# Value sums of the sample attention: from VectorE and GpSimd to TensorE, with the key sums' additions batched

## The diff under test

The value sums become matmuls: a slice of 128 columns of a page is the stationary operand, the probabilities of that slice's two heads are the two moving columns, and all 32 pages of a sample add into the same two columns of the PSUM bank `M1`. `sample_weights` picks for each half of the partitions the column of its own head. The key sums of a whole sample go to a larger `KTMP` and are added to `SCR` once per sample; the query row of a sample is copied to `M1`, from which VectorE's key products read it. SyncE reads the four page numbers of a group together, in one unrolled loop, and the load of `PW` moves behind the keys, into space that `KTMP` shares.

```diff
-        PW = sb("PW", [P, NW, P])
+        with nc.sbuf_tensor("PW", [P, NW, P], F32) as PW:
+            pass
+        KTMP = sb("KTMP", [P, 2, PAGES, HB])
...
-        def values_of(eng, multiply_add, pages_of, which, used, own):
...
-                own.link(multiply_add(v, v, prob.to_broadcast([P, n * HB, HD]), ALU.mult))
...
+            for g in range(GROUPS):
+                pages = pages_of(g)
...
+                elif g > 3:
+                    sp.wait_ge(v_used, g - 3)
+                for j in range(PG):
+                    page_in(a["cv"], pages[j], VSLOT[g % 4][:, j], v_loaded[g % 4])
...
-            def value_sum(b):
...
+            def values(g):
+
+                b, p0 = g // 8, (g % 8) * PG
+                if g == 0:
+                    pe.wait_ge(sprob, 1)
+                pe.wait_ge(v_loaded[g % 4], 16 * PG * (g // 4 + 1))
+                for j in range(PG):
+                    for c in range(NW):
+                        at = (b * NW + c) * 2
+                        mm = pe.matmul(M1[:, at:at + 2], VSLOT[g % 4][:, j, c * P:(c + 1) * P],
+                                       SCR[:, b, p0 + j, 2 * c:2 * c + 2], start=g + j + c == 0,
+                                       stop=g == GROUPS - 1 and j == PG - 1 and c == NW - 1)
+                mm.then_inc(v_used, 1)
...
+                k = item[1] * NB + item[2]
+                for g in range(VALUES[k - 1] if k else 0, VALUES[k]):
+                    values(g)
                 if len(late) == 2:
                     results(*late.pop(0))
...
-                    dve.wait_ge(qb_loaded, 16 * (b + 1))
+                    if g % 8 == 0:
+                        dve.wait_ge(qb_loaded, 16 * (b + 1))
+                        wait(dve, kd_mul, g)
+                        nc.vector.tensor_copy(M1[:], QB[:, b % 2]).then_inc(q_psum, 1)
+                        dve.wait_ge(q_psum, b + 1)
...
-                    TT(ring, ring, QB[:, b % 2:b % 2 + 1, :].to_broadcast([P, KD, NW * P]), ALU.mult
+                    TT(ring, ring, M1[:].rearrange("p (a f) -> p a f", a=1).to_broadcast([P, KD, NW * P]), ALU.mult
...
-                    TT(dst, dst, KTMP[:, q % 2], ALU.add).then_inc(k_added, 1)
+                    if g % 8 == 0:
+                        dve.wait_ge(kp_red, g)
+                        dve.wait_ge(kd_red, g)
+                        TT(SCR[:, b - 1], SCR[:, b - 1], KTMP[:, (b - 1) % 2], ALU.add).then_inc(k_added, 1)
...
                     h, step, k = attend(x)
-                    for g in range(VALUES[k - 1], VALUES[k]):
-                        values(g)
...
-            own = Own(pool, own_pool)
-            values = values_of(pool, TT, slice_of_pool, 1, v_used_pool, own)
-            for g in range(GROUPS):
-                values(g)
-            pool.wait_ge(v_used_dve, GROUPS)
+            pool.wait_ge(v_used, GROUPS)
```

More of the change, by code:

```diff
@@ L150 @@
 PT_ROUNDS = ROUNDS[-1]
-PAR_LOADS = 5
+PAR_LOADS = 4
 ACT_OUTS = 8
 KD = 2
-V_POOL = (2, 2)
 K_PLAN = {u: (4 if u < 9 else 3) for u in range(5, 24)}
@@ L244, in trunk @@
         TOT = sb("TOT", [P, 2, HB])
-        KTMP = sb("KTMP", [P, 2, PG, HB])
         MX = sb("MX", [P, B, HB])
@@ L298, in trunk @@
             HF[:, 1, s * PG * 512:(s + 1) * PG * 512].rearrange("p (g f) -> p g f", g=PG) for s in range(2)]
-        VACC = [[QB[:, 0], QB[:, 1]],
-                [HF[:, 0, s * 512:(s + 1) * 512] for s in range(2)]]
         CV = [KF[:, 0:CVW], KF[:, CVW:2 * CVW]]
@@ L355, in trunk @@
         tile_done = sem("tile_done")
-        v_used_dve = sem("v_used_dve")
-        v_used_pool = sem("v_used_pool")
+        v_used = sem("v_used")
+        pw_in = sem("pw_in")
+        q_psum = sem("q_psum")
         p_ready = sem("p_ready")
@@ L398, in trunk @@
         summed = sem("summed")
-        v_summed = sem("v_summed")
         att_in_lo = sem("att_in_lo")
@@ L530, in _ @@
             sp.dma_start(SELC[:], a["selc"]).then_inc(par_in, 16)
-            sp.dma_start(PW[:], a["pw"]).then_inc(par_in, 16)
             sp.dma_start(FPRM[:], a["fprm"][0]).then_inc(fpar_in, 16)
@@ L535, in bcast_row, with pages_of, page_in @@
                 return t[bass.ds(row, 1), :].to_broadcast([P, NW * P])
[L537 to L545, removed]
+            def pages_of(g):
+                return nc.values_load_multi_w_load_instructions(
+                    PT[0:1, g * PG:(g + 1) * PG], engines=(mybir.EngineType.SP,), min_val=0,
+                    max_val=a["ck"].shape[0] - 1,
+                    skip_runtime_bounds_check_because="the DMA that takes it checks it against the cache's bounds")[1]
+            def page_in(cache, page, dst, loaded):
+                sp.dma_start(dst, cache[bass.ds(page, 1)].rearrange("a p f -> (a p) f")).then_inc(loaded, 16)
             sp.wait_ge(qrow_sbuf, 1)
@@ L562, in _ @@
                     sp.dma_start(QB[:, b % 2], bcast_row(o["q_scr"], b)).then_inc(qb_loaded, 16)
[L563 to L578, removed]
+                pages = pages_of(g)
+                wait(sp, kd_red, g - 1)
+                for j in range(KD):
+                    page_in(a["ck"], pages[j], KDS[g % 2][:, j], kd_loaded[g % 2])
+                wait(sp, kp_red, g - 2)
+                for j in range(KD, PG):
+                    page_in(a["ck"], pages[j], KPS[g % 3][:, j - KD], kp_loaded[g % 3])
+            for g in range(GROUPS):
+                pages = pages_of(g)
+                if g < 2:
+                    sp.wait_ge(kd_red, GROUPS - 1 + g)
+                    sp.wait_ge(kp_red, GROUPS)
+                elif g == 2:
+                    sp.wait_ge(tile_done, T_IE + 24)
+                elif g > 3:
+                    sp.wait_ge(v_used, g - 3)
+                for j in range(PG):
+                    page_in(a["cv"], pages[j], VSLOT[g % 4][:, j], v_loaded[g % 4])
+                if g == 3:
+                    sp.wait_ge(k_added, B)
+                    sp.dma_start(PW[:], a["pw"]).then_inc(pw_in, 16)
+            sp.wait_ge(v_used, GROUPS)
             sp.wait_ge(p_ready, HB * NB)
@@ L832, in _ @@
             for x, item in enumerate(ORDER):
[L833 to L837, removed]
                 wait(pe, s_free[x % 2], x // 2)
@@ L853, in _ @@
                         turns(*late[1])
-                        value_sum(B - 1)
                         sample_sums()
@@ L864, in _ @@
                     turns(*late[-1])
+                k = item[1] * NB + item[2]
+                for g in range(VALUES[k - 1] if k else 0, VALUES[k]):
+                    values(g)
                 if len(late) == 2:
                     results(*late.pop(0))
-                late.append((item[1], BLOCKS[item[2]], item[1] * NB + item[2]))
+                late.append((item[1], BLOCKS[item[2]], k))
             pe.wait_ge(sfeat, 1)
@@ L944, in _ @@
                         t = T_PM[g]
+                        pe.wait_ge(pw_in, 16)
                         pe.wait_ge(pz_ready, g + 1)
@@ L1250, in attend @@
                     result(*late[1])
-                    act.wait_ge(v_summed, B)
                     conv_high(0)
@@ L1549, in key_group @@
                     key_sums(g - 1, KPS[(g - 1) % 3], KD, k_mul, kp_red)
[L1550 to L1553, removed]
-                    TT(dst, dst, KTMP[:, q % 2], ALU.add).then_inc(k_added, 1)
+                    if g % 8 == 0:
+                        dve.wait_ge(kp_red, g)
+                        dve.wait_ge(kd_red, g)
+                        TT(SCR[:, b - 1], SCR[:, b - 1], KTMP[:, (b - 1) % 2], ALU.add).then_inc(k_added, 1)
                 if g < GROUPS:
-                    wait(dve, k_added, g - 1)
+                    wait(dve, k_added, b - 1)
                     key_sums(g, KDS[slot], 0, kd_mul, kd_red)
@@ L1560, in key_sums @@
                 dve.wait_ge(multiplied, g + 1)
-                nc.vector.tensor_reduce(KTMP[:, g % 2, p0:p0 + 2].rearrange("p g h -> p (g h)"),
+                at = (g % 8) * PG + p0
+                nc.vector.tensor_reduce(KTMP[:, (g // 8) % 2, at:at + 2].rearrange("p g h -> p (g h)"),
                                         pages.rearrange("p g (h d) -> p (g h) d", d=HD),
@@ L1657, in _ @@
             key_group(GROUPS)
-            dve.wait_ge(k_added, GROUPS)
+            dve.wait_ge(k_added, B)
             nc.vector.tensor_reduce(MX[:], SCR[:].rearrange("p b g h -> p b h g"), AX.X, ALU.max).then_inc(smax_ready, 1)
@@ L1677, in sample_weights @@
                 dve.wait_ge(fin_psum, 1)
-                dve.wait_ge(v_summed, B)
                 for par in range(2):
@@ L1683, in sample_weights @@
                     own.link(nc.vector.tensor_copy(c4(3)[r], by_b(M1[r, 64:128].rearrange("p (b h) -> p b h", b=B))))
-                own.link(nc.vector.tensor_copy(c4(8), M1[:, 0:NW * B].rearrange("p (b c) -> p c b", b=B)))
+                    own.link(nc.vector.tensor_copy(c4(8)[r], by_b(M1[r, 0:64].rearrange("p (b h) -> p b h", b=B))))
                 own.link(nc.vector.tensor_copy(SM[:, 9], M1[:, 160:192]))
```

(4 more changed lines are left out.)

## The program it belongs to

```python
def fox_sample(q, k, v, logf, k_past, v_past, logf_past):
    ...
    s_past = (jnp.einsum('bqhd,bkhd->bhqk', q, k_past.astype(q.dtype)).astype(jnp.float32) * scale
              + (f_q[..., :, None] - f_cum[..., None, :p_len]))
    ...
    p = jax.nn.softmax(jnp.concatenate([s_past, s_new], axis=-1), axis=-1).astype(v.dtype)
    o = (jnp.einsum('bhqk,bkhd->bqhd', p[..., :p_len], v_past.astype(v.dtype))
         + jnp.einsum('bhqk,bkhd->bqhd', p[..., p_len:], v))
```

## Where the time went without the edit

| | before |
|---|---|
| median of 3 runs | 3184.96 us |
| profiled execution, span | 3186.0 us |
| TensorE matmul busy | 2803.9 us (88%), 16284 instructions |
| VectorE busy | 1671.9 us (52%) |
| GpSimd busy | 1259.0 us (40%) |
| ScalarE busy | 724.3 us (23%) |
| moved by DMA | 286.61 MB |

### Profiler output for the unedited kernel

One profiled execution on the slowest core, in us unless ns is written; L12 is line 12 of the kernel. 1 busy time (PEld: TensorE's weight loads), 2 busy tenths in 40 slices (PEclk: granted clock), 3 DMA queues, 4 the chain that ended last, 5 costly groups with the idle time before them and its releaser, 6 DMA issues.

```text
span 3186.0 us, 43186 instructions
## 1 busy us (share of the span) xinstructions
PE 2803.9 (88%) x16284; PEld 2694.9 (85%) x16284; DVE 1671.9 (52%) x1784; ACT 724.3 (23%) x1100; POOL 1259.0 (40%) x734
## 2 busy tenths in 40 slices
PE   4958665788889899999999879888999999999996
PEld 3958664666779899999999869887898999999996
DVE  5299998989882633333333460037636333333336
ACT  4201003222221312111112142224423111121111
POOL 3266565988772333333323232124024333243330
PEclk9979885555558999999999989996899999999998
DMA  3376664545542111111111121132111111111111
GB/s 114 128 253 220 230 209 153 165 149 175 165 129 98 29 45 53 46 46 46 46 39 53 45 83 47 47 105 98 62 62 34 47 46 46 39 53 46 46 49 53
DMA packets 121646, 286.61 MB, mean 90 GB/s; under 512 B 20117, under 2 KB 21014, under 8 KB 121018
## 3 DMA queue, kind: packets, MB, share of 16 engines
q1 hardware_dynamic: 84474, 170.34, 16.0%
q10 hardware_dynamic: 36736, 113.72, 11.4%
q0 software_dynamic: 320, 1.05, 0.1%
HBM read 262.86 MB, written 22.18 MB: 89 GB/s over the span
## 4 chain that ended last, share of the span: by engine, by line
PE 64%; DVE 22%; issue 5%; DMA 4%; ACT 2%; SPq 1%; POOL 1%; ACTq 0%; DVEq 0%; POOLq 0%
PE G L643 58%; DVE KTMP L1561 3%; DMA XT<-in_ck 2%; DVE HF L499 2%; DVE XT L499 2%; DVE QB L516 2%; DVE QT L1531 1%; DVE HF L512 1%; DVE XT L1637 1%; DVE QB L512 1%; DVE HF L516 1%; DVE KT L1508 1%; PE G L688 1%; SPq L544 1%; PE M L774 1%
## 5 line engine op out<-in xcount | busy, mean ns | idle before, releaser
L1915 POOL TENSOR_TENSOR WLO<-WRAW,WHI 128x1024 fp32r<-128x1024 f32 x192 | 465.8, 2431 | 1385.1 <-ACT WHI L1336 831.3
L643 PE MATMUL G<-HHI,WHI 128*128 128x344 f32 x3408 | 737.8, 325 | 74.2 <-DVE XT L1614 26.6
L643 PE MATMUL G<-HLO,WHI 128*128 128x344 f32 x3408 | 733.8, 324 | 0.0
L643 PE MATMUL G<-HHI,WLO 128*128 128x344 f32 x3408 | 727.4, 322 | 0.0
L643 PEld LDWEIGHTS G<-HHI,WHI 128*128 128x128 f32 x3408 | 581.9, 191 | 79.3 <-issue 42.4
L643 PEld LDWEIGHTS G<-HLO,WHI 128*128 128x128 f32 x3408 | 586.8, 192 | 0.0
L643 PEld LDWEIGHTS G<-HHI,WLO 128*128 128x128 f32 x3408 | 576.5, 190 | 0.0
L1733 DVE TENSOR_TENSOR XT<-XT,G 128x1032 f32<-128x1032 f32 x192 | 236.0, 1229 | 401.4 <-PE G L643 386.6
L643 PE MATMUL G<-HIDH,WHI 128*128 128x344 f32 x1056 | 224.1, 321 | 14.0 <-issue 14.0
L1945 POOL TENSOR_TENSOR XT<-XT,QB 128x1024 f32<-128x1024 f32 x64 | 170.7, 2668 | 156.4 <-DMA XT<-in_ck 155.4
L643 PE MATMUL G<-HIDH,WLO 128*128 128x344 f32 x1056 | 225.6, 322 | 0.0
(11 more groups left out here) (303 smaller groups left out, 3738.1 us busy)
## 6 DMA issues: line engine op xcount, KB each, us to landing
WRAW<-in_w ACTq DMA_DIRECT2D x192, 512.0 KB, 3.6
XT<-in_ck SPq DMA_DIRECT2D x256, 256.0 KB, 2.9
XT<-in_cv SPq DMA_DIRECT2D x128, 256.0 KB, 3.2
HF<-in_cv SPq DMA_DIRECT2D x128, 256.0 KB, 3.2
XT<-in_xp SPq DMA_DIRECT2D x2, 4096.0 KB, 16.6
x_scr<-XT SPq DMA_DIRECT2D x1, 4128.0 KB, 13.6
XT<-x_scr SPq DMA_DIRECT2D x1, 4128.0 KB, 12.3
out_y<-XT SPq DMA_DIRECT2D x8, 516.0 KB, 3.0
```

Source lines behind the costliest of these rows:

```text
L643: mm = pe.matmul(out[:, c], w, x[:, c * TC:(c + 1) * TC], start=first and n == 0, stop=last and n == 2)
L1915: TT(WLO[:, s], WRAW[:, s], WHI[:, s].bitcast(F32), ALU.subtract).then_inc(w_lo, 1)
```

## A guess before measuring

VectorE was taken to bound the key stage and TensorE, at half clock, the changed value stage: 3185 + 323 for values - 60 for keys = 3448 us; predicted 3450 us, range 3375 to 3515, slower 0.86.

## Measured

| | before | after |
|---|---|---|
| time, median | 3185.51 us (3183.05 to 3189.09, 4 runs) | 3470.53 us (3469.75 to 3473.36, 4 runs) |
| ratio | | 1.09, 95% interval 1.0885 to 1.0916 |
| profiled execution, span | 3186.0 us | 3469.3 us |
| all-reduce that ends the key stage | 524.3 us | 481.4 us |
| first matmul of the output projection | 971.0 us | 1256.2 us |

The kernel became 285 us slower. The table's last three rows divide this: the key stage ends 42.9 us earlier, the value stage grows from 446.7 to 774.8 us, by 328.1 us, and what follows is the same within 2 us.

What follows compares the result with a forecast made beforehand.

Steps and rivals of the forecast that it cites:

- The new products: Value stage: 16 products per group on TensorE, 64 groups, 2,048 records at 223 ns each, 457 us.
- the stage at 750 us: Value stage: TensorE's new and other work together 722 to 775 us, taken as 750, 323 us more than before.
- the old partition sum: Old value sum on TensorE, page-shaped stationary operands, one moving column: 16 records in 3.57 us at half clock, 223 ns each.
- The rest of TensorE's work: Value stage: between load share and matmul share of 427 us, 294 to 347, less 29 of old sums: 265 to 318.
- VectorE would no longer be in the way: Value stage: VectorE, which set the pace there before, gives its sums to TensorE and stops bounding it.
- 60 of the 84 us: Key stage: group falls from 5.1 to 3.8 us, but page loads with two buffers limit the counted gain to 60 us.
- the additions: Key stage: VectorE loses 56 of its 64 small additions, 1,226 ns each, 69 us.
- the 24 allowed: Key stage: part of the 84 us not counted, since a page load takes about 2.8 us plus issue, with two buffers.
- The strongest way to the other side: Value stage: full TensorE warms to 2.4 GHz, 750 us become some 390, kernel near 3085 us; chance one in eight.
- the same kind of work: From 952.6 us, over 8 us of loads of 128 columns with few moving ones, TensorE almost gapless, clock staying 0.50.
- a frequency beside each of the two levels: TensorE's clock: 1.2 GHz given for the granted 0.50, 2.4 GHz for a warmed TensorE.
- The 390 us for the stage: Value stage at 2.4 GHz, in place of 750 us, in the clock case given one in eight.

Runs made afterwards that it cites:

- the key part alone: The changed kernel with its value sums put back on VectorE and GpSimd as before: 3144.63 us, ratio 0.9879 to the kernel before the change (4 runs).

## Afterwards

### Why the prediction was right

Main cause, outright: TensorE became the engine that sets the value stage, and it works there at half its clock. The 1,024 value products, each shown as two records of about 0.21 us, made 437 us of new work, and the stage went from 447 to 775 us while TensorE was busy in 752.0 of 753.7 us at a granted clock of 0.50. With the value sums put back on VectorE and GpSimd, and all else as changed, the kernel took 3144.6 us instead of 3470.5: the value part costs 326 us. With half of the products left out it took 3251.6 us, 0.214 us less for each record gone, and TensorE was still full (398.9 of 400 us in a window of the stage).

- **The new products were put at 457 us for 64 groups, the stage at 750 us, 323 us more.** Right: 328 us more. The price came from the old partition sum, which has nearly the same shape of operands (one moving column for two) at the same clock, 0.223 us a record or 457 us; the new products measured 437 us, 0.213 us a record. Most of the difference lies in the counting: 0.223 us includes the end of the last record, and from the start of the sum to the start of the next work it is 0.214 us. The rest of TensorE's work was put at 265 to 318 us and measured 315, the upper end: here the matmul row, not the load row, told what the other work costs. That 750 us came within 4 us of the measured 753.7 is in part luck: the products were put 20 us too high, and the middle of the range for the rest over 20 us too low.
- **VectorE would no longer be in the way.** Right. It has 75 us of work in 754 us. The 370 us that VectorE and the 370 us that GpSimd lost bought nothing once TensorE had become the slowest.
- **The key stage was to gain 60 of the 84 us of work that VectorE loses there.** The mechanism was right, its size somewhat too large: 43 us in the trace, and the run with the key part alone was 39 us faster than before (ratio 0.9879, interval 0.9852 to 0.9906). The term that was mis-sized is the additions: they were priced at 1.23 us each, the mean of one stretch; over the stage it is 1.05 us, and they gave 56.5 us net, not 69. New waits for GpSimd, not in the sum, took 3.5 us. The wait for key pages took back 25.6 us, close to the 24 allowed: VectorE waits 40.7 us instead of 15.1, while a page lands 4.1 us after its issue instead of 2.9. The 17 us between 60 and 43 are most of the 22 us by which 3448 us was too low.
- **The strongest way to the other side was the clock: were a full TensorE granted the full clock, 3085 us.** It did not happen. The prediction held against it that the same kind of work had stayed at 0.50, and so it was: the loads of 128 columns with two moving ones left the clock at 0.50 for 750 us on end, though the matmul row had no gaps. The prediction sets a frequency beside each of the two levels; no run shows one. The traces show the levels, 0.50 and 1.00, and in the kernel before 344-column matmuls 0.287 us apart at the one (from 971.99 us) and 0.157 us apart at the other (from 976.57 us). The 390 us for the stage were the author's estimate, about half of 750. The level does decide the sign. When the pages moved, 512 columns a product, against 8 stationary columns, the clock was 0.99, a group took 3.53 instead of 6.69 us, TensorE's other work 180 instead of 315 us, and the kernel 3128.4 us (one run), 55 us less than before the change; that kernel does not keep the samples' sums apart. The first records of this form, still at the half clock, began 0.85 us apart instead of 0.43, which makes 6.8 us a group: without the clock the form gains nothing. Nor are stationary pages barred from the full clock: with three matmuls of 320 columns put before each product, a product and its three companions took 0.67 us in stretches at 1.0 and 1.23 us in stretches at 0.50, and each fall came within 4 us of the start of the same four 8-row matmuls of the attention. With one such matmul the clock stayed at 0.50 and the kernel took 3743.9 us; with three, two thousand matmuls more, it took 3720.7 us.

A full matmul row went with either level: 752.0 of 753.7 us were busy at 0.50 in the kernel as changed, and with the pages moving 415.0 of 416.7 us at 0.99.

### What to carry to other kernels

Before sums are moved to TensorE, price them by a record of the same shape at the clock that the stage has, and add them to what TensorE does there already; idle time of the engine that gives the work away is no gain once TensorE is the slowest. When an f32 operand of 128 columns is used only once, try to let it move and make the small one stationary: at the half clock the two forms cost the same here (6.69 and 6.8 us a group), and without other matmuls added only the moving form had the full clock through the stage (0.99 against 0.50). A full matmul row said nothing of the clock here (752.0 of 753.7 us at 0.50, 415.0 of 416.7 us at 0.99); read the granted clock beside it.

### What was not expected of the hardware

- **The clock stays low under full load.** TensorE ran 750 us almost without a gap at 0.50, and even 1,010 us with a quarter of the records being 320-column matmuls (1,004 of 4,181). With three times as many of them the clock went to and fro between 0.50 and 1.0, with TensorE busy in 1,003.8 of 1,010.0 us.
- **A small addition cost as much as a large one.** In the key stage a VectorE addition of 128x32 took 1.05 us on average beside GpSimd's products; at 520.02 us, when GpSimd had nothing left, the same one took 0.19 us. The 45 of the 64 that took over 1 us all end when a product of GpSimd ends, within 0.1 us: the first one below at 154.13 us, GpSimd's at 154.08 us. The 128x256 one that replaced it took 1.33 us on average and 0.42 us when GpSimd was idle. The products of VectorE took 1.56 us on average with both operands in SBUF, and 1.22 us, never more, with the query row in PSUM. What makes VectorE wait for GpSimd's product there, no run shows.

```profile
151.67 2.41 POOL L1945 TENSOR_TENSOR XT<-XT,QB 128x1024 f32<-128x1024 f32 x1 [0.95 <-DMA XT<-in_ck]
152.96 1.17 DVE L1554 TENSOR_TENSOR SCR<-SCR,KTMP 128x32 f32<-128x32 f32 x1
...
520.02 0.19 DVE L1554 TENSOR_TENSOR SCR<-SCR,KTMP 128x32 f32<-128x32 f32 x1
```

- **The price of a record by the clock.** At the full clock f32 products with one moving column took 0.12 us a record in the odd layer of the kernel after (8 records from 2479.48 to 2480.44 us, clock 1.00); at the half clock a record of the value products, with two moving columns, took 0.21 us, 1.8 times that. The records at the full clock:

```profile
2479.48 1.03 PE L925 MATMUL M<-QT,HF 128*128 128x1 f32 x8
2480.44 0.48 PE L941 MATMUL G<-SCR,CON 4*128 4x128 f32 x2
```
